# Where layer 1's output projection is computed: tiles made whole behind the last division for two of four blocks

### Which function is being tuned?

```python
def dilated_mixture_attention(h, w_qkv, w_out):        # layer 1
    qkv = (h @ w_qkv).reshape(b, s, 3, 3, 16, 64)      # three (window, dilation) groups
    outs, lses = [], []
    for gi, (win, dil) in enumerate(((128, 1), (512, 4), (2048, 16))):
        ...
        o, lse = banded_attention(q, k, v, slopes, dil, win // (2 * dil), 64)
        ...
    wts = jax.nn.softmax(jnp.stack(lses), axis=0)      # merged by softmax denominators
    o = jnp.einsum('gbsh,gbshd->bshd', wts, jnp.stack(outs))
    return o.reshape(b, s, 1024) @ w_out               # the projection of this case

def reference(x, ...):
    for i in range(2):
        x = x + (attention of layer i)(rmsnorm(x, norm_mix[i]))
        x = x + swiglu(rmsnorm(x, norm_ffn[i]), w_gate[i], w_up[i], w_down[i])
    return rmsnorm(x, norm_final)
```

### Which lines change?

`outproj` gets three kinds of part: 0 is chunks 0 to 3, 1 is chunks 4 to 7, 2 is all eight. For blocks 3 and 2 part 0 stays beside the last head pair's attention and part 1 stays behind it. For blocks 0 and 1 both parts are replaced by part 2, whole tiles of eight matmuls and one addition, behind the last division. The filler of j = 7 is so 16 pieces in place of 32, of which 12 in place of 27 are paced between the steps, and the rest follows the last division. All eight weight units are taken by one base and released at the end, in place of four and four.

```diff
--- before.py
+++ after.py
@@ -469,7 +469,8 @@
         yield from self.release(9)
 
     def outproj(self, si, part, tb):
-        n = self.take(("ob", 4 * part), 0)
+
+        n = self.take(("ob", 0))
         for oc in range(8):
             yield ("o1", (si, part, tb, oc), self.bank(), n)
             yield None
@@ -484,7 +485,7 @@
             if slot == 0 and some == (0, 1):
 
                 yield from self.rest(filler)
-                filler, pieces, done, at = (self.projections(si, j + 1), 36, 0, 0) if j < 7 else (final, 27, 0, 0)
+                filler, pieces, done, at = (self.projections(si, j + 1), 36, 0, 0) if j < 7 else (final, 12, 0, 0)
             for k, gi in enumerate(some):
                 yield ("s1", (si, j, slot, gi), (scored + k) % 2)
             if before is not None:
@@ -521,9 +522,8 @@
 
     def final1(self, si):
 
-        for tb in (3, 2, 0, 1):
+        for tb in (3, 2):
             yield from self.outproj(si, 0, tb)
-        yield from self.release(4)
 
     def layer1(self, si):
         self.use_banks(range(8))
@@ -533,10 +533,10 @@
         self.use_banks([6, 7])
         yield from self.attention1(si, self.final1(si))
         self.use_banks(range(8))
-        yield from self.rest(self.outproj(si, 1, 0))
+        yield from self.rest(self.outproj(si, 2, 0))
         for tb in range(1, 4):
-            yield from self.rest(self.around(self.outproj(si, 1, tb), self.norm(3, si, tb - 1, "act", 4)))
-        yield from self.release(4)
+            yield from self.rest(self.around(self.outproj(si, 2 if tb < 2 else 1, tb), self.norm(3, si, tb - 1, "act", 4)))
+        yield from self.release(8)
 
     def steps(self):
         for tb in range(2):
@@ -973,12 +973,13 @@
         elif kind == "o1":
             _, event, bank, n = step
             si, part, tb, oc = event
-            weights(*range(n, n + 4))
-            pe.wait_ge(self.s_dve, ("divide1", (si, 4 * part + 3, 3)))
+            kcs = (range(0, 4), range(4, 8), range(8))[part]
+            weights(*[n + kc for kc in kcs])
+            pe.wait_ge(self.s_dve, ("divide1", (si, kcs[-1], 3)))
             self.open_bank(bank)
-            for kc in range(4):
+            for kc in kcs:
                 mm = nc.tensor.matmul(PS[bank][:, :], RING[:, (n + kc) % NSLOT, 128 * oc:128 * oc + 128],
-                                      self.Bh[:, 4 * part + kc, :, 32 * tb:32 * tb + 32], start=(kc == 0), stop=(kc == 3))
+                                      self.Bh[:, kc, :, 32 * tb:32 * tb + 32], start=(kc == kcs[0]), stop=(kc == kcs[-1]))
             mm.then_inc(*self.s_tile.up(("o1", event)))
             self.newest = ("o1", event)
```

### What did one profiled run look like?

The page is one execution under the profiler, slowest core; times in us unless marked ns, Lnnn a source line. Parts: engine busy times, 40 slices in busy tenths (PEclk is TensorE's granted clock), DMA queues, the critical chain, the costliest instruction groups (busy, mean ns, idle before and its releaser), DMA issues.

```text
span 3881.1 us, 70964 instructions; the slowest of 8 cores (3875.5 to 3881.1 us)
## 1 busy us (share of the span) xinstructions
PE 3769.8 (97%) x28480; PEld 1940.4 (50%) x28480; DVE 1509.6 (39%) x2478; ACT 1261.0 (32%) x1862; POOL 324.5 (8%) x546
## 2 busy tenths in 40 slices
PE   7999999999999989999999999999999999899998
PEld 3444444566666644444444444445666666344444
DVE  5672222433334364221467612124343434632214
ACT  5861011234333343101267510122333333421012
POOL 2111010000000000101021110100000000010000
PEclk9999999999999999999999999999999999999999
DMA  5214132121212223414322240421221221233212
GB/s 120 34 23 71 20 55 36 58 34 29 31 29 32 29 63 44 58 21 59 98 88 34 33 68 12 63 49 42 31 31 29 31 31 29 58 55 47 33 25 87
DMA packets 73037, 176.56 MB, mean 45 GB/s; under 512 B 8336, under 2 KB 8336, under 8 KB 70288
## 3 DMA queue, kind: packets, MB, share of 16 engines
q0 software_dynamic: 66816, 121.66, 21.2%
q1 hardware_dynamic: 5904, 50.36, 3.6%
HBM read 268.46 MB, written 25.17 MB: 76 GB/s over the span
## 4 chain that ended last, share of the span: by engine, by line
PE 86%; ACT 6%; DVE 4%; issue 3%; DMA 1%; ACTq 0%; DVEq 0%; SPq 0%
PE ps L903 31%; PE ps L834 18%; PE ps L914 16%; PE ps L930 7%; ACT PT L1059 2%; PE ps L945 2%; PE ps L980 2%; PE ps L965 2%; PE ps L891 2%; DVE A L1121 2%; PE ps L969 1%; PE ps L823 1%; PE ps L861 1%; PE ps L877 1%; PE ps L881 1%
## 5 line engine op out<-in xcount | busy, mean ns | idle before, releaser
L903 PE MATMUL ps<-A,RING 128*128 128x512 bf16 x5632 | 1227.7, 380 | 14.7 <-DVE xT L1169 8.7
L903 PEld LDWEIGHTS ps<-A,RING 128*128 128x128 bf16 x5632 | 552.0, 98 | 688.1 <-issue 31.7
L834 PE MATMUL ps<-A,RING 128*128 128x512 bf16 x3712 | 840.5, 381 | 14.8 <-ACT SCR L1047 3.3
L1086 ACT ACTIVATE PT<-ps 128x512 bf16<-128x512 f32 x352 | 210.0, 597 | 1267.0 <-PE ps L903 1266.9
L1178 DVE TENSOR_TENSOR SCR<-ps,PT 128x512 bf16<-128x512 f32 x352 | 243.1, 691 | 958.3 <-PE ps L903 929.7
L914 PE MATMUL ps<-SCR 128*128 128x512 bf16 x2816 | 611.2, 379 | 0.0
L834 PEld LDWEIGHTS ps<-A,RING 128*128 128x128 bf16 x3712 | 349.4, 98 | 456.6 <-issue 64.6
L1059 ACT ACTIVATE PT<-ps 128x1024 bf16<-128x1024 f32 (+2 forms) x320 | 296.2, 968 | 581.6 <-PE ps L945 581.6
L765 POOL DMA_DIRECT2D RING<-wts x376 | 200.1, 537 | 3149.7 <-PE ps L903 1284.4
L914 PEld LDWEIGHTS ps<-SCR 128*128 128x128 bf16 x2816 | 275.5, 98 | 332.3
L930 PE MATMUL ps<-RING,A 128*128 128x128 bf16 x6144 | 373.1, 222 | 6.3 <-DVE SCR L1199 2.1
(11 more groups left out here) (69 smaller groups left out, 2200.8 us busy)
## 6 DMA issues: line engine op xcount, KB each, us to landing
RING<-wts POOLq DMA_DIRECT2D x376, 256.0 KB, 4.5
SCR<-wts POOLq DMA_DIRECT2D x88, 256.0 KB, 7.6
xT<-xin SPq DMA_DIRECT2D x7, 2048.0 KB, 9.6
xs<-xT SPq DMA_DIRECT2D x4, 2048.0 KB, 6.7
xT<-xs SPq DMA_DIRECT2D x4, 2048.0 KB, 12.2
yout<-xT SPq DMA_DIRECT2D x4, 2048.0 KB, 6.9
yout<-xT SPq DMA_DIRECT2D x16, 512.0 KB, 3.1
xT<-xin SPq DMA_DIRECT2D x4, 512.0 KB, 8.5
```

The costliest lines, as they stand in the source:

```text
L834: mm = nc.tensor.matmul(PS[bank][:, :], unit(n, kc), A[:, kc, TS[tb]], start=(kc == 0), stop=(kc == 7))
L903: mm = nc.tensor.matmul(PS[bank][:, :], unit(u, kc), A[:, kc, TS[tb]], start=(kc == 0), stop=(kc == 7))
L1086: nc.scalar.activation(out=self.SG[:, sg % NPT, :], in_=PS[bg][:, :], func=AF.Silu).then_inc(*self.s_act.up(("silu", sg)))
```

### What were the times without the change?

| | |
|---|---|
| time, median of 3 runs | 3884.42 us |
| the profiled execution's time | 3882.15 us |
| its span (slowest core) | 3881.1 us |
| spans of the 8 cores | 3875.5 to 3881.1 us |
| TensorE matmul busy | 3769.8 us (97%), 28480 matmuls |
| VectorE busy | 1509.6 us (39%), 2478 instructions |
| ScalarE busy | 1261.0 us (32%), 1862 instructions |
| output projection matmuls of layer 1 (L980) | 512, of 128x512, 120.4 us |

### What did the forecast say?

TensorE's largest stall in the last head pair was waiting for PSUM banks. Saving 18.5 us there against 14.1 behind the division, with 0.5 more gained, nets near 5 a sequence: 3884.4 - 10 = 3874 us, range 3864 to 3886.

### Faster or slower?

New time over old: 0.9976, so close to no change.

| | before | after |
|---|---|---|
| time, median of 11 runs each | 3884.77 us | 3875.26 us |
| ratio to before, 95% interval | | 0.9976 [0.9965, 0.9988] |
| the profiled execution's time, its span | 3882.15, 3881.1 us | 3874.22, 3873.2 us |
| spans of the 8 cores | 3875.5 to 3881.1 us | 3866.0 to 3873.2 us |
| VectorE busy, instructions | 1509.6 us, 2478 | 1487.8 us, 2446 |

The kernel is 9.5 us faster (3884.77 - 3875.26), a quarter of a per cent. The matmuls are the same in number, and 32 additions are gone from VectorE. The following times of other kernels are medians of their undisturbed executions, because in the others one die or both ran at a lower clock and took up to 17% longer; taken so, before is 3884.2 and after 3874.5 us.

A forecast was written before the change was run, and what follows sets the result against it.

The forecast's parts named there:

- The cause: Layer 1's last head pair: projection pieces wait for PSUM banks VectorE empties behind the division, 11.3 us in seven waits.
- term 2: Behind the last division: 16 moved pieces of 0.88 us add 14.1 us a sequence, less about 0.5 us.
- Term 1: Layer 1's last head pair: a slot falls by about 4.2 us, the head pair by 17, with its start 18.5.
- The additions: Behind the last division: banks and additions run looser in the two whole blocks, worth about 0.5 us more.
- The weights: FFN start: weights come later, but four units are already there, so no new wait is expected.
- The other side: Last head pair: removed pieces only uncover the wait for exponentials; slot falls 2.5 us, pair saves 10, end takes 14.1; 3892 us.

### Why was the prediction right?

Forecast were 3874 us (3884.4 - 10) and a range of 3864 to 3886; measured were 3875.26 against 3884.77, so 9.5 us gained. The direction and the total were right, but two terms of the sum were both too large, and their errors cancelled in part.

**The cause.** The forecast said that the third piece of a step waits for a bank whose addition is queued behind the division on VectorE, 11.3 us in seven waits per head pair, and that fewer pieces there would end most of it. After the change that wait is 1.2 us in one. Two kernels show what it costs without moving the 16 pieces. With all pieces left in their steps and only one addition put ahead of each division, the wait fell to 6.4 us and the kernel took 3871.4 us. With at most two pieces a step, so that no piece needs a bank twice in one step, the wait fell to 1.2 us and the kernel took 3868.7 us, while 24 pieces stayed paced through the head pair, against 12 in the change. The Trainium skill, "Perfetto Trace Analysis", section "Tensor Engine Instruction (MATMUL, LD_WEIGHTS)", says that VectorE, ScalarE and GpSimd are strictly first in, first out; the trace agrees, as in the slot read for the forecast the additions started at 1424.04 us, when the division, begun at 1423.43 us and 0.69 us long, was ending.

Most of what the ended waits freed was used up again. The rows show the slowest core's first sequence, the head pair from its first piece on and the stage behind it, before and after the change (length, busy us of TensorE and then of its weight load, VectorE, ScalarE and GpSimd, then the granted clock):

```profile
1378.80:1435.26 56.46, 43.99 (x501) 20.84 (x502) 35.39 (x62) 24.45 (x31) 0.00 (x0) 0.97 0.23 79
1435.26:1478.37 43.11, 36.67 (x164) 15.83 (x165) 37.73 (x59) 20.47 (x36) 4.25 (x8) 1.00 0.23 31
...
1379.55:1419.57 40.02, 30.70 (x441) 15.91 (x442) 25.10 (x47) 24.12 (x31) 0.00 (x0) 0.96 0.33 110
1419.57:1473.91 54.34, 48.98 (x225) 21.82 (x225) 37.24 (x58) 20.49 (x36) 4.24 (x8) 0.99 0.17 27
```

The waits for additions fell by 10.1 us, but TensorE's idle time in the head pair only from 12.5 to 9.3 us. Its other waits there grew from 1.5 to 8.2 us: 5.5 us for the division, the rest for exponentials and multiplications. Behind the head pair its idle time fell from 6.4 to 5.4 us, which the forecast did not have (see term 2). So the main cause of the measured 9.5 us is that TensorE idles some 3.1 us less in each last head pair (12.5 to 9.3 here, 13.0 to 9.9 by the mean of the 16 head pairs of the eight cores), as the waits for banks ended; a second, smaller one is the stage behind, where 60 more matmuls, 13.0 us of work, added 11.2 us. With two pieces a step the idle time of a head pair is 6.7 us and the granted clock there 0.97, after the change 9.9 us and 0.93; that is where its further 5.8 us come from.

**Term 1, the head pair falls by 18.5 us: too large.** Measured are 14.7 us by the median of eight cores (59.6 to 44.9), and 16.4 us on the core and sequence that the prediction was read from (56.5 to 40.0, from its first projection piece on). The slot that the forecast looked at was sized well: 13.2 us fell to 8.7 and was expected between 8.5 and 9.8. The forecast took four slots to fall by 4.2 us each and 1.5 us more at the start. On that core, from one slot's first value sums to the next's:

| part of the last head pair | before, us | after, us | fell by |
|---|---|---|---|
| first piece to the first slot's sums | 7.53 | 4.41 | 3.1 |
| first slot | 13.18 | 10.32 | 2.9 |
| second slot | 13.70 | 8.59 | 5.1 |
| third slot | 13.15 | 8.67 | 4.5 |
| last slot, to the end of the last stall | 8.90 | 8.03 | 0.9 |

Three slots fell by 4.2 us in the mean, as forecast. The last one was 8.9 us long before and fell by 0.9 only; the start gave 3.1 us and not 1.5. What was left out altogether is the granted clock. After idle stretches in the first slots TensorE runs for a while at the lower of its levels (1.2 and 2.4 GHz). The two sequences of one core after the change show the price: the same eight matmuls took 1.90 us in one and 3.48 us in the other. The windows around the slow ones, of the slowest core's second sequence (length, busy us of each engine, then the granted clock):

```profile
3298.00:3303.00 5.00, 3.02 (x54) 1.55 (x50) 2.08 (x3) 4.02 (x7) 0.00 (x0) 1.00 0.61 118
3303.00:3308.00 5.00, 3.79 (x46) 2.01 (x48) 3.12 (x6) 2.09 (x4) 0.00 (x0) 0.73 1.00 334
3308.00:3313.00 5.00, 4.79 (x72) 2.40 (x68) 2.59 (x5) 3.09 (x4) 0.00 (x0) 0.92 0.99 301
3313.00:3318.00 5.00, 3.32 (x34) 1.61 (x35) 2.87 (x7) 2.24 (x3) 0.00 (x0) 0.76 0.33 143
```

TensorE was busy for 3.0 of 5 us, the clock fell to 0.73, rose, and fell again to 0.76 in the stretch in which TensorE idled 1.7 us for the division. One head pair with the same program, in the kernel with the tiles in halves, was granted 1.00 throughout and took 42.1 us; the change's median of 44.9 us has 0.92. So the low clock costs the change some 2.8 us of a head pair by the median, of the 3.8 us by which term 1 was too large, and some 1.1 us on the core read above (43.2 us at 0.96). The kernel before is not free of it: its four matmuls behind the stall of 3.02 us took 1.84 us against 1.02 elsewhere. With the pieces spread at two a step all cores lie between 50.1 and 50.3 us for the head pair; after the change they lie between 43.1 and 45.3, before it between 59.4 and 63.8.

**Term 2, the stage behind grows by 14.1 us less 0.5: too large.** Measured are 11.2 us (43.1 to 54.3). Three things were off. A run of 32 matmuls takes 7.07 us and one of 64 takes 13.98, so a matmul is 0.216 us; the forecast's 0.22 counts the run's tail each time. Only 15 of the 16 pieces lie behind the last stall, as the kernel before had one there already: 60 matmuls at 0.216 us are 13.0 us. And one of the two norms at which TensorE waited for ScalarE's squares no longer stalls, as 48 matmuls (10.52 us) and not 32 (7.07 us) now stand ahead of it. In all kernels here a norm with 32 matmuls ahead of it stalled and one with 48 or more did not. Its saving: its waits there fell from 2.0 us in six to 1.0 us in three, and with the gaps beside them 1.5 us were saved. 13.0 - 1.5 = 11.5, near the 11.2 measured. The Trainium skill, "TensorE: Matmul & The Clock Gate", section "Wait — 56ns, not 53.3ns?", gives 215.7 ns from start to start at 512 columns and the full clock; the trace agrees with 0.216 us. No kernel was run that changes the norm alone, so its 1.5 us are read from the traces; in the two kernels that leave the 16 pieces where they were both norms stall as before.

The two misses worked against each other: the head pair gave back 3.8 us less than forecast (14.7 for 18.5), and the stage behind took 2.4 us less (11.2 for 13.6). That 10 us in all came out so near to the measured 9.5 is in part luck.

**The additions.** The forecast gave looser banks and additions behind the division 0.5 us a sequence. With the pieces moved but the tiles left in halves, all 32 additions kept, the kernel took 3874.6 us against 3874.5: the stage behind took 54.6 us against 54.3, so the dropped additions are worth some 0.2 us a sequence. VectorE lost 22 us of work, and none of it was on the path.

**The weights.** No new wait was expected, as four units of the FFN are already loaded. That held: the FFN's first matmul waits 4.36 us for an addition before and after, and for no load.

**The other side.** The forecast's strongest way to a slower kernel was that the removed pieces only uncover the chain of exponentials and division, so that a slot falls by 2.5 us alone. The chain did come out, as the value sums wait 5.5 us for the division after the change, but the first three slots fell by 4.2 us in the mean all the same. With all pieces moved behind, the head pair sinks only to some 36 us with TensorE idle for 41% of it, and two executions took 3876.8 and 3881.4 us. At the full clock a slot without pieces takes 6.7 us:

```profile
1396.23 0.44 PE L964 MATMUL ps<-PT,SCR 128*64 128x64 bf16 x16 [1.73 <-DVE SCR L1251]
...
1402.97 0.44 PE L964 MATMUL ps<-PT,SCR 128*64 128x64 bf16 x16 [1.73 <-DVE SCR L1251]
```

With three pieces, after the change, it takes 8.7 us, and with six, two a step, 10.4. So three pieces, 2.6 us of matmuls, cost 1.9 or 1.7 us in a slot and the full 2.6 us behind it; only the seventh piece of the kernel before, at 13.2 us a slot, costs 2.8 us there. The change thus moved more pieces than paid. On cores with longer stretches at the low clock the slot without pieces took up to 8.7 us, as long as the change's with three pieces at the full clock.

By the cores' medians the change gains 3.4 us a sequence (102.7 to 99.3), 6.8 us in all, less than the 9.5 us of the times. The medians hide that six of the 16 head pairs of the kernel before took 60.9 to 63.8 us, at a granted clock of 0.89 to 0.94. By means over the 16 the head pair fell from 60.3 to 44.6 us and the stage behind grew from 43.1 to 54.4, so 4.4 us a sequence or 8.8 in all; the mean core's span fell by 8.2 us (3878.7 to 3870.5) and the time of these two executions by 7.9. The rest to 9.5 is within the 3 us by which executions of one kernel differ. What stays open is why some cores have the low clock longer than others with the same program.

### What carries over to other kernels?

Where one engine's filler work is drained by another through few banks, count how often a bank is needed within one step and what stands ahead of its drain in that engine's queue: spreading the filler evenly (3868.7 us) or giving out one drain ahead of the slow instruction (3871.4 us) gained more than moving half of the filler away (3874.5 us). Only the piece that needs the bank again is dear, 2.8 us here; the others filled idle time and cost less where they stood, 1.7 to 1.9 us for three, than the 2.6 us they cost elsewhere. Filler moved out of a stage comes back where it goes, here 11 us of the 15 that the stage lost, and what it leaves behind can be new idle time: 10 us of ended waits became 3 us less idle. An instruction dropped from an engine for which nobody waits is worth next to nothing: 22 us of VectorE's work brought some 0.2 us a sequence.

### What did the runs show of the hardware?

The low clock is there before the change too, and grows in the emptied stage: over the 16 last head pairs the mean granted clock was 0.95 before, 0.93 after, 0.97 with at most two pieces a step, 0.98 with one piece ahead of the division, and 0.84 with no pieces. With no pieces in the last head pair the eight cores' first-sequence head pairs range from 36.0 to 41.5 us; a core with 36.3 us had a mean granted clock of 0.89 in it, and one with 41.4 us had 0.71:

```profile
1373.20:1414.60 41.40, 27.21 (x451) 17.15 (x452) 18.57 (x35) 25.85 (x33) 0.53 (x1) 0.71 0.36 110
```

Both cores carry out the same 451 matmuls there. At the FFN's start the idle time goes with the clock of what follows. Before and after the change its first 32 matmuls came after 4.36 to 4.74 us idle and took 8.5 to 9.7 us (on the slowest core at a granted clock of 0.80 before and 0.73 after); with no pieces in the head pair they came after 1.66 us idle and took 7.07 us, at 1.00.
